# Hybrid decoder trunk: the mixer's bias table from one eight-row matmul, first convolution tap on ScalarE, and a new order in the attention's tail

### What is the reference?

```python
proj = y @ w_in                                   # split into aq, ak, av, ao, ai, af, bq, bc, bqi, bki, bwi
qk = silu(causal_dwconv(concat([aq, ak]), conv_w))   # 4 taps per channel
h_a = rmsnorm(mlstm_chunkwise(qa, ka, va, log_i, log_f)) * sigmoid(ao)
# attention, for a block of 128 queries t:
_, idx = top_k(isc, 64)                           # isc: indexer scores of all keys
logits = q . k_sel * scale + rel_bias[t5_bucket(t - idx)]   # rel_bias: 32 buckets x 8 heads
o = softmax(logits) @ c_sel @ w_uv
h = h + concat([h_a, h_b]) @ w_out
```

### What does the change do?

Four edits, all in the mixer. (1) The bias matmul takes the 32x8 table itself and gives eight rows, one for each head; the DMA that writes the table repeats each row 128 times. The two small buffers lie where the decay weights `wT` come later, so ScalarE waits for that DMA ahead of the decay weights, no longer ahead of the indexer's relu. (2) The first of four taps of the convolution moves from VectorE to ScalarE. (3) Both halves of the attention's values use bank 1, so that the second waits for `attention_out(0)` and no longer for the mLSTM's outputs. (4) The low parts of units 13, 14 and 15 are made later on VectorE.

```diff
-    bias_rows = place("bias_rows", (P, B_HEADS, BIAS_W), offset=t1.next())
-    rel_wide = place("rel_wide", (BUCKETS, B_HEADS, P), offset=WT_AT)
-    bias_oh = place("bias_oh", (BUCKETS, BIAS_W), offset=WT_AT + B_HEADS * P * 4)
+    bias_oh = place("bias_oh", (BUCKETS, BIAS_W), offset=WT_AT)
+    bias_rows = place("bias_rows", (B_HEADS, BIAS_W), offset=WT_AT + BIAS_W * 4)
...
-    PV = (1, 2)
+    PV = (1, 1)
-    HCAT_BANKS = (0, 1, 5, 6)
+    HCAT_BANKS = (0, 2, 5, 6)
... sync engine
-            e.wait_ge(sig("bias_rows").sem, sig("bias_rows").at(B_HEADS))
-            e.dma_start(scratch_b[:].rearrange("(p x) -> p x", p=P),
-                        bias_rows[:, :, :].rearrange("p a b -> p (a b)")).then_inc(sig("bias_out").sem, 16)
+            e.wait_ge(sig("bias_rows").sem, sig("bias_rows").at(1))
+            e.dma_start(scratch_b[:].rearrange("(p h x) -> h p x", p=P, h=B_HEADS),
+                        bias_rows[:, :].unsqueeze(1).to_broadcast([B_HEADS, P, BIAS_W])).then_inc(sig("bias_out").sem, 16)
... scalar engine
-            for hd in range(4):
-                e.wait_ge(sig("bias_mm").sem, sig("bias_mm").at(hd + 1))
-                e.copy(bias_rows[:, hd, :], ps[:, 4 + hd, 0:BIAS_W]).then_inc(sig("bias_rows").sem, 1)
+            e.wait_ge(sig("bias_mm").sem, sig("bias_mm").at(1))
+            e.copy(bias_rows[:, :], ps[0:B_HEADS, 4, 0:BIAS_W]).then_inc(sig("bias_rows").sem, 1)
...
-            for hd in range(4, B_HEADS):
-                e.wait_ge(sig("bias_mm").sem, sig("bias_mm").at(hd + 1))
-                e.copy(bias_rows[:, hd, :], ps[:, hd, 0:BIAS_W]).then_inc(sig("bias_rows").sem, 1)
... in conv_input(n)
+                e.wait_ge(sig("proj_out").sem, sig("proj_out").at(n + 1))
+                e.wait_ge(sig("conv_pad").sem, sig("conv_pad").at(1))
+                for j in (c, c + 1):
+                    e.activation(qk[:, j, :], conv_in[:, j, 0:SEQ], ACT.Copy, scale=gains[:, ROW_CONV + j:ROW_CONV + j + 1]).then_inc(sig("tap").sem, 1)
...
             conv_input(3)
-            e.wait_ge(sig("bias_out").sem, sig("bias_out").at(16))
             relu_index(0)
...
+            e.wait_ge(sig("bias_out").sem, sig("bias_out").at(16))
             decay_weights((0, 1))
... vector engine
-            e.wait_ge(sig("table_loaded").sem, sig("table_loaded").at(16 * N_TABLE_DMAS))
-            e.tensor_copy(rel_wide[:, :, :], rel8[:, :].unsqueeze(2).to_broadcast([BUCKETS, B_HEADS, P])).then_inc(sig("rel_wide").sem, 1)
...
-                    e.wait_ge(sig("proj_out").sem, sig("proj_out").at(AQ + c // 2 + 1))
+                    e.wait_ge(sig("tap").sem, sig("tap").at(c + 1))
                     w = lambda j: gains[:, ROW_CONV + 8 * j + c:ROW_CONV + 8 * j + c + 1]
-                    link(e.tensor_scalar(qk[:, c, :], conv_in[:, c, 0:SEQ], w(0), None, ALU.mult))
                     for j in range(1, CONV):
...
             attention_out(0)
-            mix.make_lo(e, 13)
             mlstm_out(0)
             mlstm_scores(1)
+            mix.make_lo(e, 13)
+            mlstm_out(1)
             mix.make_lo(e, 14)
-            mlstm_out(1)
-            mix.make_lo(e, 15)
... and behind the four subtractions for x_lo
+            mix.make_lo(e, 15)
             mix.make_lo(e, 16)
... tensor engine
-            def bias_table(heads):
-                for hd in heads:
-                    e.matmul(ps[:, 4 + hd % 4, 0:BIAS_W], rel_wide[:, hd, :], bias_oh[:, :], start=True,
-                             stop=True).then_inc(sig("bias_mm").sem, 1)
+            def bias_table():
+                e.wait_ge(sig("table_loaded").sem, sig("table_loaded").at(16 * N_TABLE_DMAS))
+                e.matmul(ps[0:B_HEADS, 4, 0:BIAS_W], rel8[:, :], bias_oh[:, :], start=True, stop=True).then_inc(sig("bias_mm").sem, 1)
... in attend(t)
+                if t == 1:
+                    e.wait_ge(sig("attn_out").sem, sig("attn_out").at(1))
...
-            bias_table(range(4))
+            bias_table()
             project(1)
...
-            e.wait_ge(sig("bias_rows").sem, sig("bias_rows").at(4))
-            bias_table(range(4, B_HEADS))
             project(2)
...
             mlstm_values(1)
-            e.wait_ge(sig("h_raw").sem, sig("h_raw").at(A_HEADS))
             attend(1)
```

More of the change, by code:

```diff
@@ L738, in _ @@
             e.memset(eps_col[:, :], EPS).then_inc(sig("consts").sem, 1)
-            link(e.memset(conv_in[:, :, 0:CONV - 1], 0.0))
+            e.memset(conv_in[:, :, 0:CONV - 1], 0.0).then_inc(sig("conv_pad").sem, 1)
             link(e.memset(v_ones[:, :, :, P:P + 1], 1.0))
@@ L854, in _ @@
             link(e.scalar_tensor_tensor(out=g2[:, :], in0=gate_f[:, :], scalar=0.0, in1=g1[:, :], op0=ALU.min, op1=ALU.subtract))
-            e.wait_ge(sig("bias_mm").sem, sig("bias_mm").at(B_HEADS))
+            e.wait_ge(sig("bias_mm").sem, sig("bias_mm").at(1))
             one_row = wT[0:A_HEADS, 0, 0:SEQ]
@@ L1012, in _ @@
             project(0)
-            e.wait_ge(sig("rel_wide").sem, sig("rel_wide").at(1))
-            bias_table(range(4))
+            bias_table()
             project(1)
@@ L1023, in _ @@
             ins.then_inc(sig("latT_mm").sem, 1)
-            e.wait_ge(sig("bias_rows").sem, sig("bias_rows").at(4))
-            bias_table(range(4, B_HEADS))
             project(2)
             e.wait_ge(sig("latT").sem, sig("latT").at(1))
-            e.wait_ge(sig("bias_rows").sem, sig("bias_rows").at(6))
+            e.wait_ge(sig("bias_rows").sem, sig("bias_rows").at(1))
             for t in range(T):
@@ L1833, in build @@
             *(f"{tag}_{name}" for tag in ("pool", "route") for name in ("squares", "total", "rms", "rstd")))
-    hand_on(("q_rms", "h_rms", "gate_cols", "gate_rows", "rel_wide", "ki_twice", "cols", "consts"),
+    hand_on(("q_rms", "h_rms", "gate_cols", "gate_rows", "bias_mm", "ki_twice", "cols", "consts"),
             "route_loaded", "route_g_loaded", "route_w_scaled", "route_T", "route_x", "route_logit", "route_chosen", "route_ranks")
```

### What did one profiled run look like?

The page is one execution under the profiler, slowest core; times in us unless marked ns, Lnnn a source line. Parts: engine busy times, 40 slices in busy tenths (PEclk is TensorE's granted clock), DMA queues, the critical chain, the costliest instruction groups (busy, mean ns, idle before and its releaser), DMA issues.

```text
span 1496.6 us, 20091 instructions
## 1 busy us (share of the span) xinstructions
PE 1437.0 (96%) x7123; PEld 1212.5 (81%) x7123; DVE 1190.5 (80%) x1290; ACT 1048.0 (70%) x1267; POOL 41.3 (3%) x47
## 2 busy tenths in 40 slices
PE   6997799999999799999999999999999999999997
PEld 5997788888888688888888888888888888888777
DVE  4698365455464999899999899999999989999965
ACT  5665354444365688888888888788888888888754
POOL 0000000000010300000000000000000000010000
PEclk9998899999999899999999999999999999999999
DMA  6731395777238699999999999999999999999930
GB/s 186 240 113 57 109 393 202 263 268 273 76 120 325 221 395 394 379 393 378 359 395 377 365 394 385 364 385 387 375 372 391 372 369 393 376 366 395 394 124 29
DMA packets 206645, 454.73 MB, mean 304 GB/s; under 512 B 9100, under 2 KB 38908, under 8 KB 206464
## 3 DMA queue, kind: packets, MB, share of 16 engines
q1 hardware_dynamic: 201024, 433.05, 79.2%
q0 software_dynamic: 5568, 20.97, 3.5%
HBM read 436.71 MB, written 17.30 MB: 303 GB/s over the span
## 4 chain that ended last, share of the span: by engine, by line
PE 82%; DVE 3%; ACT 1%; issue 1%; ACTq 0%; DVEq 0%
PE ps L388 26%; PE ps L390 26%; PE ps L389 26%; PE ps L1739 2%; DVE w_lo L1393 1%; ACT w_hi L1387 1%; PE ps L1746 0%; DVE hid L1672 0%; PE ps L1756 0%; PE ps L1521 0%; PE ps L1942 0%; PE ps L1950 0%; DVE h L1697 0%; PE ps L2090 0%; DVE sc L2053 0%
## 5 line engine op out<-in xcount | busy, mean ns | idle before, releaser
L1393 DVE TENSOR_TENSOR w_lo<-raw,w_hi 128x1024 fp32r<-128x1024 f32 x756 | 910.1, 1223 | 166.8 <-ACT w_hi L1387 126.5
L1387 ACT CAST w_hi<-raw 128x1024 fp32r<-128x1024 f32 x756 | 790.8, 1053 | 294.9 <-PE ps L390 293.0
L388 PE MATMUL ps<-w_hi,x_hi 128*128 128x512 f32 x1120 | 443.0, 396 | 13.4 <-DVE w_lo L1393 13.1
L390 PE MATMUL ps<-w_hi,x_lo 128*128 128x512 f32 x1120 | 437.7, 391 | 0.0
L389 PE MATMUL ps<-w_lo,x_hi 128*128 128x512 f32 x1120 | 437.3, 390 | 0.0
L388 PEld LDWEIGHTS ps<-w_hi,x_hi 128*128 128x128 f32 x1120 | 211.2, 189 | 56.5 <-DVE w_lo L1393 13.9
L390 PEld LDWEIGHTS ps<-w_hi,x_lo 128*128 128x128 f32 x1120 | 211.0, 188 | 44.9
L389 PEld LDWEIGHTS ps<-w_lo,x_hi 128*128 128x128 f32 x1120 | 211.4, 189 | 42.4
L388 PE MATMUL ps<-w_hi,hidT_hi 128*128 128x512 f32 x560 | 219.5, 392 | 1.1 <-DVE hidT_lo L1503 1.1
L390 PE MATMUL ps<-w_hi,hidT_lo 128*128 128x512 f32 x560 | 218.4, 390 | 0.0
L389 PE MATMUL ps<-w_lo,hidT_hi 128*128 128x512 f32 x560 | 217.8, 389 | 0.0
(11 more groups left out here) (320 smaller groups left out, 1205.1 us busy)
## 6 DMA issues: line engine op xcount, KB each, us to landing
raw<-in_w_up_m SPq DMA_DIRECT2D x56, 2048.0 KB, 9.2
raw<-in_w_gate_m SPq DMA_DIRECT2D x56, 2048.0 KB, 9.3
raw<-in_w_down_m SPq DMA_DIRECT2D x56, 2048.0 KB, 9.0
raw<-in_w_up_d SPq DMA_DIRECT2D x7, 2048.0 KB, 7.7
raw<-in_w_gate_d SPq DMA_DIRECT2D x7, 2048.0 KB, 13.8
raw<-in_w_down_d SPq DMA_DIRECT2D x7, 2048.0 KB, 9.1
mix_raw<-in_w_in_e SPq DMA_DIRECT2D x12, 1024.0 KB, 7.9
x_rows<-slot_out POOLq DMA_DIRECT2D x4, 2048.0 KB, 13.9
```

The lines of the kernel that those rows point to most:

```text
L388: e.matmul(dst, xh, wh, start=first, stop=False)
L390: return e.matmul(dst, xl, wh, start=False, stop=last)
L1387: e.copy(self.hi_slot(n, q)[:, :], raw[n % RING][:, c]).then_inc(self.hi_made.sem, 1)
L1393: e.tensor_tensor(w_lo[n % RING][:, c], raw[n % RING][:, c], self.hi_slot(n, q)[:, :].bitcast(F32), ALU.subtract).then_inc(self.lo_made.se ...
```

### What were the times without the change?

| | |
|---|---|
| median of 3 runs | 1497.64 us (1497.07 to 1498.46) |
| profiled execution, its own time | 1498.1 us |
| its span | 1496.6 us |
| PE busy | 1437.0 us (96%) |
| DVE busy | 1190.5 us (80%) |
| ACT busy | 1048.0 us (70%) |
| mean granted TensorE clock | 0.98 |
| DMA | 454.73 MB, mean 304 GB/s |

### What happened to the run time?

Slower: a run takes 0.87% more time than it did.

The changed kernel took 1511.7 us (median of 4 runs, 1510.65 to 1512.22), the kernel before 1498.05 us beside it; the ratio is 1.0087 with an interval of 1.007 to 1.0105. It is 13.7 us slower, where 11.5 us less was forecast, and it lies far outside the range.

The account below looks back on a forecast made before the run. TensorE sets the pace to about 57 us, VectorE to 129 us, then the engines ping-pong; 4.9 + 3 + 3 - 1 + 2, counted as 11.5 us, gives 1486.2 us; expected 1486.5 us, between 1482.5 and 1492.0 us.

Parts of the forecast that it names:

- The DMAs that repeat the bias start some 12 us earlier, while compute comes 8 us earlier, so the weights should keep up.: In the mixer's early part: bias DMAs start 12 us earlier against compute's 8 us, so weight loads cause no delay.
- The way to the other side: Write from eight partitions, several times slower, delays unit 6's load; 14 us there gives 1500.5 us; chance of slower 0.03.
- The sum: All gains and losses in the first 174 us added: 4.9 + 3 + 3 - 1 + 2, given as about 11.5 us.
- First term: Bias matmuls on TensorE: one of eight remains, 4.9 us go; the low clock behind them goes too, about 3 us.
- Second and third term: First taps leave VectorE, 3.0 us gained, 1 us lost to ScalarE's taps; TensorE's tail waits shrink, 2 of 5 us.
- What follows should shift as it stands.: Everything after the first 174 us, where the change acts, should move earlier unchanged.

### Why was the prediction wrong?

The main cause of the measured outcome is the DMA that writes the bias table. Read from eight rows on neighbouring partitions it took 31.9 us instead of 6.0, and half of the load of weight unit 5 stood behind it: issued at 26.7 us, it landed at 61.1 us, and ScalarE, which waited 19.2 us for it, then VectorE and TensorE, ran dry. With the eight rows four partitions apart, the write took 10.3 us and the kernel 1489.9 us instead of 1511.7: the slow write costs 21.8 us (20.4 us at the end of the mixer in the traces) and turns a gain of 8.2 us into a loss of 13.7 us.

Point by point, by the trace with the rows four apart, where the write doesn't hold anything up:

- **The step that failed: "The DMAs that repeat the bias start some 12 us earlier, while compute comes 8 us earlier, so the weights should keep up."** It asks when the write starts and gives it no term for how long it takes; it holds only if the new write, of the same bytes, takes about as long as the old one. The rate had gone from 1.57 MB / 6.0 us = 262 GB/s to 49 GB/s. With rows side by side (two groups of four partitions) the write ran at 49 GB/s, two apart (four groups) at 100, four apart (eight groups) at 200, and from 32 rows (eight groups too, twice the engines) at 200 again: 25 GB/s for each group of four partitions. That holds for two to eight groups; from all 128 partitions, 32 groups, the old write had 262 GB/s and not 32 times 25. The Trainium skill (SBUF — State Buffer, Door 1: The DMA port swizzle) has four neighbouring partitions on one port, with 435 GB/s for 16 ports, or 27 GB/s each; the runs agree, with 25 GB/s for each group.
- **The way to the other side** was named: a write from eight partitions that is several times slower and holds back a load, 14 us there. The mechanism was right and got far too small a chance (0.03 for slower). Its size was short too, 14 us where the slow write cost 21.8: the load hurt first was unit 5, half of which stood right behind the write, and not unit 6, whose load SyncE issues behind its wait for the write. With units 5 and 6 issued ahead of the slow write the kernel took 1507.5 us, 4 us less, and a wait of 18.5 us came back at unit 7, whose load SyncE issued only behind the write and its read-back.
- **The sum.** 4.9 + 3 + 3 - 1 + 2 is 11.9 us and not 11.5; the 0.4 us don't matter here.
- **First term, the bias matmuls, 7.9 us by TensorE's pace up to the first convolution input.** ScalarE copies that input at 53.82 us in the kernel before and at 45.85 us with the rows four apart: 8.0 us, as forecast. The reason given for 3 us of it doesn't hold as told. With all eight thin matmuls put back and the rest of the change kept, the granted clock behind them was 1.00, where it had been 0.56 and 0.51; it was 0.55 ahead of them instead, where a low stretch that ended at about 20.9 us in the kernel before lasted to about 23.7. The windows of that kernel with the eight matmuls put back (stretch, length, busy of PE, PEld, DVE, ACT, POOL; granted clock, DMA share, GB/s), the last two of them around and behind the two groups of bias matmuls:

```profile
21.00:24.00 3.00, 3.00 (x17) 3.00 (x17) 1.53 (x3) 0.00 (x0) 0.00 (x0) 0.55 1.01 340
...
27.00:31.00 4.00, 4.00 (x25) 3.04 (x24) 1.51 (x4) 3.88 (x9) 0.00 (x0) 1.00 0.12 36
...
38.00:42.00 4.00, 4.00 (x34) 4.00 (x35) 2.36 (x2) 2.35 (x3) 0.00 (x0) 1.00 0.75 295
```

  So the low clock need not follow the thin matmuls. In that execution the first convolution input came 1.6 us earlier than before, with the same work ahead of it. So of the 8.0 us an estimated 4.9 are seven matmuls that went, at the 0.7 us that each took before (2.8 us for four); the other 3 are owed to the clock, which falls in one execution here and in another there, and that this term came out to 0.1 us is in part luck. Why the clock falls where it does, the runs leave open.
- **Second and third term, taps and tail, 3 - 1 + 2 = 4 us.** These rows bound the stretch from the copy of the first convolution input to the next stage's first operation on ScalarE, in the kernel before and then with the rows four apart:

```profile
53.82 0.59 ACT L665 COPY conv_in<-ps 128x512 f32<-128x512 f32 x1 [1.78 <-PE ps L390]
175.04 0.20 ACT L404 ACTIVATE stat<-eps_col 128x1 f32<-128x1 f32 x1 [13.32 <-PEq L483]
```

```profile
45.85 0.59 ACT L661 COPY conv_in<-ps 128x512 f32<-128x512 f32 x1 [1.79 <-PE ps L390]
163.81 0.20 ACT L404 ACTIVATE stat<-eps_col 128x1 f32<-128x1 f32 x1 [13.31 <-PEq L483]
```

  It took 121.2 us before (53.82 to 175.04), 117.9 us with the bias table put back (52.27 to 170.20) and 118.0 us with the rows four apart (45.85 to 163.81): 3.3 us, a little less than forecast, and independent of the bias. No run changes taps or tail alone, but VectorE's first mLSTM scores, where the tail begins, divide the stretch: they start at 128.66 us before and at 118.18 us with the rows four apart. Up to there it took 74.8 us before and 72.3 us after (72.8 with the bias table put back), some 2 to 2.5 us less where 3 - 1 = 2 was forecast for the taps; behind it 46.4 us before and 45.6 us after (45.2), about 1 us less where 2 were forecast. In the tail, TensorE's wait for the mLSTM's outputs went from 3.0 to 1.5 us and the one of 2.0 us went away, but it now waits 2.6 us for the gated outputs and 1.3 us for a copy of the probabilities: what two waits lost came back in two others.
- **"What follows should shift as it stands."** It didn't quite. The mixer without the slow write ended 11.2 us earlier (175.04 to 163.81 us), near the 11.9 us that the terms add up to, but the kernel was only 8.2 us faster. The matmuls that put the last expert's rows back in place begin 44.3 us before the end in the kernel before and 46.9 us before it in the changed one. In code that the change doesn't touch, and behind a pause of TensorE of some 2.5 us that all the executions have, the clock fell. The kernel before, then the changed one, 10 us behind those matmuls (columns as in the windows above):

```profile
1462.30:1467.30 5.00, 4.45 (x20) 3.68 (x20) 5.00 (x11) 4.97 (x8) 0.00 (x0) 1.00 0.00 0
```

```profile
1472.20:1477.20 5.00, 4.48 (x11) 3.53 (x12) 5.00 (x11) 4.97 (x8) 0.00 (x0) 0.50 0.00 0
```

  The same 44 us (44.3 and 44.5) were seen in the kernel before and in one execution with the rows four apart, and 47 us (46.8 to 47.3) in every other changed kernel, the timed one with the rows four apart included. So the 2.6 us are in the profiled loss too: the changed kernel's span is 12.5 us longer, 9.1 us of it up to the end of the mixer, 0.8 us between, 2.6 us in this last stretch. Since the same kernel shows both, it isn't the change's work directly; whether the change makes it more frequent stays open.

### What carries over to other kernels?

The price of a DMA doesn't follow from its bytes: where a change packs its source into few partitions, work out a rate from the groups of four partitions that it reaches, and look at what is queued behind it. Spread the rows: putting them four partitions apart costs one matmul with 32 output rows instead of 8 and a small copy, and made 21.8 us of difference here. Putting the next two loads ahead of the slow transfer gave 4 us, because the third load then waited. Where a way to the other side rests on a step that no row shows, such as a transfer of a new shape, it needs a chance to match, not the few per cent that are left over.

### What did the runs show of the hardware?

Reads of SBUF by DMA ran at 25 GB/s for each group of four partitions: 49 GB/s from two groups, about 102 from four, about 200 from eight. From eight groups the number of engines made no difference: eight engines at half of the busy share moved as much as sixteen at nearly the full one, so a busy DMA engine may only be waiting at its source. Short pieces were not the trouble either: the same piece of 1,536 bytes came once in 249 ns on each engine from neighbouring rows and about once in 61 ns from rows four apart (1,536 bytes at an eighth of 200 GB/s).

A 1 MB load issued right behind the slow write, which ran on eight engines, moved 512 of its 1,024 packets during the write and the rest only after it, and landed 34.4 us after its issue. Behind the write of 32 rows, which kept all the engines busy, none of the next load's packets moved until that write was nearly through.

The granted clock of TensorE fell from 1.00 to 0.50, the lower of its two levels, for some 7 us at the same place of unchanged code in six of the eight profiled executions, behind the same short pause, and not in the other two; that is worth some 2.6 us, a fifth of what the change moved.
